# Expert weights moved as whole matrices of 4 MB through four slots, in place of halves of 2 MB through nine places

## The chip, the core and the metric

The kernel runs on one core of one Trainium2 chip. The metric is the device time in microseconds, the median of several executions. A profile of one execution goes with it.

## What is computed

One layer of an encoder: x has 256 rows of 2048 float32 values. Attention comes first (two head groups, each normalised, then an output projection and a layer norm), then a mixture of experts in which every row goes to one of 4 groups and to 2 of the 8 experts in it:

```python
g_idx = top_1(softmax(x @ w_group + b_group))
e_idx = top_2((x @ w_router + b_router)[g_idx])
for gi in range(N_GROUPS):                      # 4 groups of 8 experts
    h = silu(x @ w_gate[gi]) * (x @ w_up[gi])   # 2048 -> 512, each expert
    y = y + (h * gate[:, gi]) @ w_down[gi]      # 512 -> 2048
x = layer_norm(alpha * x + y, ln2_g, ln2_b)
```

Each of the 32 experts has three matrices (gate, up, down) of 4 MB in float32, 403 MB (402.7 million bytes) in all, and all of them are read.

## The kernel before

**Order of the work.** The input projection, the 32 heads, the output projection and the first layer norm run from 0 to about 403 us. Then the router picks the experts, and the expert loop runs from about 429 us to 1354 us. A short second layer norm and the store of the output end the kernel.

**The expert loop.** The rows that chose an expert are gathered in blocks of 32. `blocks` holds each expert's number of blocks (at least one) and the number of blocks ahead of it. TensorE goes through the experts in a fixed order. For each block it does gate (32 matmuls, line 1219), up (32, line 1219), the scatter of the block before into the sum (line 1202), turns of gate and up (line 1233), the gather of the next block's rows (line 1179), some small turns, and down (32 matmuls, line 1266). VectorE and ScalarE take the results out of PSUM. An expert with two blocks reads its three matrices twice, so they stay in place until its last block has read them.

**The places.** Four tensors `ring0` to `ring3` of 4 MB hold two halves each; a ninth half lies in `reg_v`, which is free after the first layer norm. `half_ring` lists the nine places, and half `k = 6 * e + j` of expert `e` goes to place `k % 9`. A half is 128 partitions with a run of 16 KB each.

**SyncE's queue.** SyncE issues all weight loads in order (`expert_half`, line 409). The first eight halves wait for the output projection to be done with the ring, the ninth for the first layer norm (`x1_ready`). From then on, half `k` waits until TensorE has read half `k - 9`, by one semaphore for each half of each matrix (`gate_begun`, `gate_filled`, `up_begun`, `up_filled`, `y_begun`, `y_filled`), counted to the end of that expert's last block:

```python
before_e, before_j = divmod(k - HALVES, EXPERT_HALVES)
...
sp.wait_ge(half_read[before_j], ends)
```

As SyncE works in order, one wait holds up all loads behind it. After the last half it issues the gain and bias of the second layer norm (lines 434 and 435) into a place that was given back.

**TensorE's waits.** Ahead of each half's 16 matmuls TensorE waits for that half to land (`half_landed`), six waits in a block.

Of the kernel before, what the change touches and what calls it, by code (L numbers as in the profile page):

```python
# [36 lines left out]
EXPERTS = GROUPS * EPG  # L37
# [5 lines left out]
NEG = -1e30  # L43

SLOTS = 4
HALVES = 2 * SLOTS + 1
EXPERT_HALVES = 6
PARTS = 4
PC = KC // PARTS
# [3 lines left out]
OUT_UNITS = D // 512  # L53
SPLIT_UNITS = IN_UNITS + OUT_UNITS
# [29 lines left out]
def build(nc, x, w_in, rel_bias_a, sinks_b, gain_a, gain_b, w_out, ln1_g, ln1_b, w_group, b_group,  # L84
# [12 lines left out]
    with ctx:  # L97
# [69 lines left out]
        ye_hi = reg_q_r[:, 2048:2560]  # L167
        ye_lo = reg_q_r[:, 2560:3072]
        half_ring = [ring[slot][:, h * UNIT // 2:(h + 1) * UNIT // 2] for slot in (2, 3, 0, 1) for h in range(2)]
        half_ring.append(reg_v[:, 0:4096])  # L170
        ln2_gb = half_ring[EXPERTS * EXPERT_HALVES % HALVES].rearrange("p (w d) -> p w d", w=2)
        squares = half_ring[(EXPERTS * EXPERT_HALVES + 1) % HALVES][:, 0:D]
        slot_gate = small[:, 56:57]
# [7 lines left out]
        part_read = sem("part_read")  # L181
# [125 lines left out]
        def expert(e):  # L307

            return e // GROUPS + e % GROUPS * EPG

        def half_place(e, j):
            return (e * EXPERT_HALVES + j) % HALVES

        def half_count(e, j):

            return ((e * EXPERT_HALVES + j) // HALVES + 1) * 16

# [69 lines left out]
        @block.sync  # L387
        def _(sp):
            def x_half(half):
                cols = slice(half * D // 2, (half + 1) * D // 2)  # L390
                sp.dma_start(x_sb[:, :, cols], x_v[:, :, cols]).then_inc(x_landed[half], 16)

            x_half(0)
            for k in range(SPLIT_UNITS):
                u = IN_ORDER[k] if k < IN_UNITS else k - IN_UNITS
                src = (win_v if k < IN_UNITS else wout_v)[:, :, u * 512:(u + 1) * 512]
                if k == 1:
                    sp.wait_ge(ext_built, 1)
                    sp.dma_start(ext_dram.ap().rearrange("(a h) n -> h a n", a=2), ext_sb).then_inc(ext_stored, 16)
                for q in range(PARTS):  # L400
                    if k >= 2:
                        sp.wait_ge(part_read, (k - 2) * PARTS + q + 1)
                    sp.dma_start(raw_part(k, q).rearrange("p (c n) -> p c n", n=512), src[:, q * PC:(q + 1) * PC, :]
                                 ).then_inc(part_landed[k % 2][q], 16)
                    if k == 0 and q == 0:
                        x_half(1)

            def expert_half(e, j):
                sp.dma_start(half_ring[half_place(e, j)], half_src[j][expert(e)]
                             ).then_inc(half_landed[half_place(e, j)], 16)  # L410

            half_read = (gate_begun, gate_filled, up_begun, up_filled, y_begun, y_filled)
            ends = None
            for e in range(EXPERTS):
                for j in range(EXPERT_HALVES):
                    k = e * EXPERT_HALVES + j
                    if k < 2 * SLOTS:
                        sp.wait_ge(part_read, (SPLIT_UNITS - (1 if k < SLOTS else 0)) * PARTS)
                    elif k < HALVES:
                        sp.wait_ge(x1_ready, OUT_UNITS)  # L420
                    else:
                        before_e, before_j = divmod(k - HALVES, EXPERT_HALVES)
                        if k == HALVES:
                            sp.wait_ge(blocks_ready, 1)
                        if before_j == 0:
                            ends = sp.value_load(blocks[0:1, EXPERTS + before_e + 1:EXPERTS + before_e + 2], min_val=1, max_val=64)
                        sp.wait_ge(half_read[before_j], ends)
                    expert_half(e, j)

            ends = sp.value_load(blocks[0:1, 2 * EXPERTS - 1:2 * EXPERTS], min_val=1, max_val=64)
            sp.wait_ge(up_filled, ends)
            sp.dma_start(ln2_gb[:, 0, :], ln2_g.broadcast_to([P, D])).then_inc(ln2_landed, 16)
            sp.dma_start(ln2_gb[:, 1, :], ln2_b.broadcast_to([P, D])).then_inc(ln2_landed, 16)

            for j in range(OUT_UNITS):
                cols = slice(j % 2 * D // 2, (j % 2 + 1) * D // 2)
                sp.wait_ge(y_final, j + 1)
                sp.dma_start(out_v[:, j // 2, cols], acc[:, j // 2, cols]).then_inc(out_stored, 16)  # L440
            sp.wait_ge(out_stored, 16 * OUT_UNITS)
# [541 lines left out]
        def _(pe):  # L983
# [221 lines left out]
            for e in range(EXPERTS):  # L1205
                nb = pe.value_load(blocks[0:1, e:e + 1], min_val=1, max_val=BLOCKS)
                g0 = pe.value_load(blocks[0:1, EXPERTS + e:EXPERTS + e + 1], min_val=0, max_val=64)
                with pe.Fori(0, nb) as b:
                    n = g0 + b


                    for m, begun, filled in ((0, gate_begun, gate_filled), (1, up_begun, up_filled)):
                        pe.wait_ge(ye_split if m else xeT_ready, n + 1)
                        for h, read in ((0, begun), (1, filled)):
                            pe.wait_ge(half_landed[half_place(e, 2 * m + h)], half_count(e, 2 * m + h))
                            w = half_view(e, 2 * m + h, FE)
                            for c in range(2):
                                for q in range(QUARTERS):
                                    ins = p.matmul(ps[q * BLOCK:(q + 1) * BLOCK, m, :],  # L1219
                                                   xeT[:, 2 * h + c, q * BLOCK:(q + 1) * BLOCK], w[:, c * 4 + q, :],  # L1220
                                                   start=h == 0 and c == 0, stop=h == 1 and c == 1)
                            ins.then_inc(read, 1)


                    pe.wait_ge(sum_added, n * 2 + 2)
                    scatter(0, ye_hi, 4, True)
                    scatter(0, ye_lo, 4, False).then_inc(sum_filled, 1)

                    def folded(m, bank, in_sb, filled):

                        pe.wait_ge(in_sb, n + 1)
                        for c in range(FC):
                            ins = p.matmul(ps[:, bank, c * BLOCK:(c + 1) * BLOCK], gu[:, m, c * P:(c + 1) * P],  # L1233
                                           fold[:, :], start=True, stop=True)
                        ins.then_inc(filled, 1)

                    folded(0, 0, gate_sb, gateT_filled)
                    pe.wait_ge(picked, n + 2)
                    select()
                    pe.wait_ge(sum_added, n * 2 + 3)  # L1240
                    scatter(1, ye_hi, 4, True)
                    scatter(1, ye_lo, 4, False).then_inc(sum_filled, 1)


                    pe.wait_ge(up_sb, n + 1)
                    pe.wait_ge(placed, n + 1)
                    for t in range(TILES):
                        ins = p.transpose(ps[:, 1, t * P:(t + 1) * P], place[:, t, :, :].rearrange("p q n -> p (q n)"),
                                          ident[:, :])
                    for t in range(TILES):  # L1250
                        ins = p.matmul(ps[:, 1, TILES * P:TILES * P + 1], place[:, t, :, :].rearrange("p q n -> p (q n)"),  # L1251
                                       ones[:, 0:1], start=t == 0, stop=t == TILES - 1)
                    ins.then_inc(place_turned, 1)
                    folded(1, 3, up_sb, upT_filled)
                    pe.wait_ge(xg_ready, n + 2)
                    turn_selected()


                    pe.wait_ge(placeT_ready, n + 1)
                    pe.wait_ge(h_ready, n + 1)  # L1260
                    for h, read in ((0, y_begun), (1, y_filled)):
                        pe.wait_ge(half_landed[half_place(e, 4 + h)], half_count(e, 4 + h))
                        wd = half_view(e, 4 + h, D)
                        for c in range(2):
                            for j in range(4):
                                ins = p.matmul(ps[j * BLOCK:(j + 1) * BLOCK, 1, :], hT[:, 2 * h + c, :],  # L1266
                                               wd[:, c, j * 512:(j + 1) * 512],
                                               start=h == 0 and c == 0, stop=h == 1 and c == 1)
                        ins.then_inc(read, 1)
# [33 lines left out]
```

## Time and profile before

| What | Value |
|---|---|
| median of 3 runs | 1372.65 us (1371.53 to 1377.34) |
| the profiled execution | 1375.4 us, its span 1373.7 us |
| TensorE busy | 1120.3 us, 82% of the span |
| mean granted clock of TensorE | 0.907 |
| HBM read | 470.11 MB, 344 GB/s over the span |

The span runs from the first to the last instruction of the profile, and all times in the rows below count from its start. A row of the timeline merges several instructions (xN); in square brackets stands the idle time ahead of them and what ended it. The granted clock is a share of TensorE's full speed, so 0.50 is the lower of its two levels, 1.2 GHz, and 1.00 the upper, 2.4 GHz. A DMA share of 1.00 means that all 16 DMA engines were busy.

### The profile page before, as it was taken

What the parts mean: (1) busy time and instruction counts of PE and PEld (TensorE: products, weight loads), DVE (VectorE), ACT (ScalarE), POOL (GpSimd) and SP (SyncE); (2) the same over time, 40 slices, a digit from 0 to 9 for tenths busy, and PEclk for the clock granted to TensorE, in tenths of its full rate; (3) what the DMA queues carried; (4) which work ended last, traced back from release to release, by engine and by line L of the source; (5) the groups of instructions that cost most, each with busy time, mean ns of one, the idle gap of its engine ahead of it and who ended that gap; (6) DMA issues with size and microseconds to landing.
All of it is one profiled execution on the core that took longest, in us unless ns stands there. A gap on an engine that the chain in (4) does not pass through costs nothing.

```text
span 1373.7 us, 21385 instructions
## 1 busy us (share of the span) xinstructions
PE 1120.3 (82%) x8267; PEld 621.5 (45%) x8267; DVE 568.8 (41%) x869; ACT 293.8 (21%) x492; POOL 120.6 (9%) x327
## 2 busy tenths in 40 slices
PE   7999999989976977667976886797676777669974
PEld 7998998868842422222432332242222222223421
DVE  6544444774443532223542342353222333225526
ACT  5434334784123100100100110110010100011112
POOL 2000000100001110000110010011000011001100
PEclk9999999999997978888999898999878888989997
DMA  9755554135494999999999999999999999996995
GB/s 357 237 184 192 191 180 150 63 125 200 158 403 183 427 427 428 427 427 428 427 427 428 427 427 430 427 427 427 428 427 427 428 427 427 427 427 295 387 427 226
DMA packets 63161, 473.63 MB, mean 345 GB/s; under 512 B 8880, under 2 KB 8944, under 8 KB 37744
## 3 DMA queue, kind: packets, MB, share of 16 engines
q1 hardware_dynamic: 56560, 463.54, 81.8%
q10 hardware_dynamic: 5376, 4.81, 1.1%
q0 software_dynamic: 1152, 4.19, 0.9%
q8 instruction: 61, 1.00, 0.3%
q14 instruction: 12, 0.10, 0.0%
HBM read 470.11 MB, written 2.15 MB: 344 GB/s over the span
## 4 chain that ended last, share of the span: by engine, by line
PE 48%; DMA 48%; DVE 3%; ACT 1%; issue 0%; DVEq 0%; SPq 0%; ACTq 0%; POOL 0%; POOLq 0%
DMA ring<-in_w_up 27%; DMA ring<-in_w_gate 21%; PE ps L1219 10%; PE ps L999 7%; PE ps L1001 7%; PE ps L1000 7%; PE ps L1266 4%; PE ps L1179 2%; PE ps L1233 2%; PE ps L1202 1%; PE ps L1071 1%; PE ps L1078 1%; PE ps L1070 1%; PE ps L990 1%; DMA reg_x<-in_x 1%; PE ps L1142 1%
## 5 line engine op out<-in xcount | busy, mean ns | idle before, releaser
L1219 PE MATMUL ps<-ring,reg_q 128*32 128x512 f32 x2144 | 325.1, 742 | 185.1 <-DMA ring<-in_w_gate 97.1
L1219 PEld LDWEIGHTS ps<-ring,reg_q 128*32 128x32 f32 x2144 | 76.2, 123 | 412.9 <-issue 243.3
L930 DVE COPY reg_q<-ps 128x512 f32<-128x512 f32 x37 | 39.0, 1053 | 497.3 <-PE ps L1219 497.3
L726 DVE TENSOR_TENSOR ring_r<-ring,ring_r 128x2048 fp32r<-128x2048 f32 x52 | 117.8, 2290 | 98.4 <-ACT ring_r L555 98.3
L555 ACT CAST ring_r<-ring 128x2048 fp32r<-128x2048 f32 x52 | 98.6, 1916 | 135.2 <-DMA ring<-in_w_in 83.5
L999 PE MATMUL ps<-reg_t_r,ring_r 128*128 128x256 f32 x416 | 117.8, 283 | 0.0
L1001 PE MATMUL ps<-reg_t_r,ring_r 128*128 128x256 f32 x416 | 117.7, 283 | 0.0
L1000 PE MATMUL ps<-reg_x_r,ring_r 128*128 128x256 f32 x416 | 117.7, 283 | 0.0
L1266 PE MATMUL ps<-ring,work 128*32 128x512 f32 x1008 | 115.8, 595 | 1.1
L678 ACT COPY reg_q<-ps 128x512 f32<-128x512 f32 x37 | 38.7, 1045 | 241.2 <-PE ps L1219 241.2
L953 DVE TENSOR_TENSOR reg_x<-ps,reg_x 128x2048 f32<-128x2048 f32 x37 | 84.4, 2281 | 0.0
L934 DVE TENSOR_TENSOR reg_x<-ps,reg_x 128x2048 f32<-128x2048 f32 x37 | 84.1, 2273 | 0.2
L999 PEld LDWEIGHTS ps<-reg_t_r,ring_r 128*128 128x128 f32 x416 | 79.9, 192 | 0.1
L1000 PEld LDWEIGHTS ps<-reg_x_r,ring_r 128*128 128x128 f32 x416 | 79.9, 192 | 0.0
L1001 PEld LDWEIGHTS ps<-reg_t_r,ring_r 128*128 128x128 f32 x416 | 79.9, 192 | 0.0
L1233 PE MATMUL ps<-fold,reg_q 128*128 128x32 f32 x592 | 79.2, 278 | 0.0
L1233 PEld LDWEIGHTS ps<-fold,reg_q 128*128 128x128 f32 x592 | 72.0, 192 | 14.8 <-issue 14.8
L1179 PE MATMUL ps<-reg_t,pick 128*32 128x512 f32 x608 | 74.8, 611 | 3.6 <-POOL pick L514 3.6
L680 ACT ACTIVATE work<-ps 128x128 f32<-128x128 f32 x37 | 10.3, 277 | 311.7 <-PE ps L1233 311.7
L685 ACT ACTIVATE reg_q_r<-ps,small 128x512 fp32r<-128x512 f32 x37 | 25.4, 687 | 218.4 <-PE ps L1266 218.4
L518 POOL COPY pick_gate<-work 128x2 f32 x37 | 6.9, 185 | 716.4 <-PE ps L1251 716.4
L1266 PEld LDWEIGHTS ps<-ring,work 128*32 128x32 f32 x1008 | 34.7, 109 | 57.5 <-issue 55.8
(210 smaller groups left out, 1397.3 us busy)
## 6 DMA issues: line engine op xcount, KB each, us to landing
ring<-in_w_gate SPq DMA_DIRECT2D x64, 2048.0 KB, 37.6
ring<-in_w_down SPq DMA_DIRECT2D x54, 2048.0 KB, 40.3
ring<-in_w_up SPq DMA_DIRECT2D x53, 2048.0 KB, 40.3
ring<-in_w_in SPq DMA_DIRECT2D x36, 1024.0 KB, 5.0
reg_v<-in_w_up SPq DMA_DIRECT2D x11, 2048.0 KB, 40.3
reg_v<-in_w_down SPq DMA_DIRECT2D x10, 2048.0 KB, 41.0
ring<-in_w_out SPq DMA_DIRECT2D x16, 1024.0 KB, 5.1
reg_v<-ext_dram POOLq DMA_DIRECT2D x8, 512.0 KB, 4.0
```

The source lines that it names most:

```text
L555: a.copy(hi_part(k, q), raw_part(k, q)).then_inc(part_hi, 1)
L726: v.tensor_tensor(lo_part(k, q), raw_part(k, q), hi_part(k, q).bitcast(f32), ALU.subtract).then_inc(part_split, 1)
L930: v.tensor_copy(gu_turned[:, 1], ps[:, 1, :].rearrange("p (m c) -> p m c", c=FC)).then_inc(up_sb, 1)
L934: v.tensor_tensor(acc[:, 0, :], ps[:, 4:8, :].rearrange("p j f -> p (j f)"), acc[:, 0, :], ALU.add).then_inc(sum_added, 1)
L953: v.tensor_tensor(acc[:, 1, :], ps[:, 4:8, :].rearrange("p j f -> p (j f)"), acc[:, 1, :], ALU.add).then_inc(sum_added, 1)
L999: p.matmul(out_, fh, mh, start=first, stop=False)
L1000: p.matmul(out_, fh, ml, start=False, stop=False)
L1001: return p.matmul(out_, fl, mh, start=False, stop=last)
L1179: ins = p.matmul(ps[q * BLOCK:(q + 1) * BLOCK, 2, :], pick[:, t, :], x1p_by_step[:, q], start=t == 0, stop=t == TILES - 1)
L1219: ins = p.matmul(ps[q * BLOCK:(q + 1) * BLOCK, m, :], xeT[:, 2 * h + c, q * BLOCK:(q + 1) * BLOCK], w[:, c * 4 + q, :], start=h == 0 and c ...
L1233: ins = p.matmul(ps[:, bank, c * BLOCK:(c + 1) * BLOCK], gu[:, m, c * P:(c + 1) * P], fold[:, :], start=True, stop=True)
L1266: ins = p.matmul(ps[j * BLOCK:(j + 1) * BLOCK, 1, :], hT[:, 2 * h + c, :], wd[:, c, j * 512:(j + 1) * 512], start=h == 0 and c == 0, stop= ...
```

## The change

A load now brings a whole matrix of 4 MB with runs of 32 KB, into one of four slots. Matrix `k = 3 * e + m` goes to slot `k % 4` of (2, 3, 0, 1), and waits until TensorE has read the whole of matrix `k - 4` in the last block of its expert. The place in `reg_v` is no longer used. TensorE waits once for each matrix, and the semaphores `gate_begun`, `up_begun` and `y_begun` are still raised, but no load waits for them. The second layer norm's gain and bias wait for `y_filled` of expert 30 in place of `up_filled`, as the slot that they use has changed.

```diff
@@ -43,7 +43,7 @@
 NEG = -1e30
 
 SLOTS = 4
-HALVES = 2 * SLOTS + 1
+HALVES = 2 * SLOTS
 EXPERT_HALVES = 6
 PARTS = 4
 PC = KC // PARTS
@@ -167,7 +167,6 @@
         ye_hi = reg_q_r[:, 2048:2560]
         ye_lo = reg_q_r[:, 2560:3072]
         half_ring = [ring[slot][:, h * UNIT // 2:(h + 1) * UNIT // 2] for slot in (2, 3, 0, 1) for h in range(2)]
-        half_ring.append(reg_v[:, 0:4096])
         ln2_gb = half_ring[EXPERTS * EXPERT_HALVES % HALVES].rearrange("p (w d) -> p w d", w=2)
         squares = half_ring[(EXPERTS * EXPERT_HALVES + 1) % HALVES][:, 0:D]
         slot_gate = small[:, 56:57]
@@ -405,32 +404,30 @@
                     if k == 0 and q == 0:
                         x_half(1)
 
-            def expert_half(e, j):
-                sp.dma_start(half_ring[half_place(e, j)], half_src[j][expert(e)]
-                             ).then_inc(half_landed[half_place(e, j)], 16)
-
-            half_read = (gate_begun, gate_filled, up_begun, up_filled, y_begun, y_filled)
+            def expert_matrix(e, m):
+                k = e * 3 + m
+                sp.dma_start(ring[(2, 3, 0, 1)[k % SLOTS]][:, :], (gate_v, up_v, down_v)[m][expert(e)]
+                             ).then_inc(half_landed[half_place(e, 2 * m)], 16)
+
+            matrix_read = (gate_filled, up_filled, y_filled)
             ends = None
             for e in range(EXPERTS):
-                for j in range(EXPERT_HALVES):
-                    k = e * EXPERT_HALVES + j
-                    if k < 2 * SLOTS:
-                        sp.wait_ge(part_read, (SPLIT_UNITS - (1 if k < SLOTS else 0)) * PARTS)
-                    elif k < HALVES:
-                        sp.wait_ge(x1_ready, OUT_UNITS)
+                for m in range(3):
+                    k = e * 3 + m
+                    if k < SLOTS:
+                        sp.wait_ge(part_read, (SPLIT_UNITS - (1 if k < 2 else 0)) * PARTS)
                     else:
-                        before_e, before_j = divmod(k - HALVES, EXPERT_HALVES)
-                        if k == HALVES:
+                        before_e, before_m = divmod(k - SLOTS, 3)
+                        if k == SLOTS:
                             sp.wait_ge(blocks_ready, 1)
-                        if before_j == 0:
+                        if before_m == 0 or k == SLOTS:
                             ends = sp.value_load(blocks[0:1, EXPERTS + before_e + 1:EXPERTS + before_e + 2], min_val=1, max_val=64)
-                        sp.wait_ge(half_read[before_j], ends)
-                    expert_half(e, j)
-
-
-
-            ends = sp.value_load(blocks[0:1, 2 * EXPERTS - 1:2 * EXPERTS], min_val=1, max_val=64)
-            sp.wait_ge(up_filled, ends)
+                        sp.wait_ge(matrix_read[before_m], ends)
+                    expert_matrix(e, m)
+
+
+
+            sp.wait_ge(y_filled, ends)
             sp.dma_start(ln2_gb[:, 0, :], ln2_g.broadcast_to([P, D])).then_inc(ln2_landed, 16)
             sp.dma_start(ln2_gb[:, 1, :], ln2_b.broadcast_to([P, D])).then_inc(ln2_landed, 16)
 
@@ -1211,8 +1208,8 @@
 
                     for m, begun, filled in ((0, gate_begun, gate_filled), (1, up_begun, up_filled)):
                         pe.wait_ge(ye_split if m else xeT_ready, n + 1)
+                        pe.wait_ge(half_landed[half_place(e, 2 * m)], half_count(e, 2 * m))
                         for h, read in ((0, begun), (1, filled)):
-                            pe.wait_ge(half_landed[half_place(e, 2 * m + h)], half_count(e, 2 * m + h))
                             w = half_view(e, 2 * m + h, FE)
                             for c in range(2):
                                 for q in range(QUARTERS):
@@ -1258,8 +1255,8 @@
 
                     pe.wait_ge(placeT_ready, n + 1)
                     pe.wait_ge(h_ready, n + 1)
+                    pe.wait_ge(half_landed[half_place(e, 4)], half_count(e, 4))
                     for h, read in ((0, y_begun), (1, y_filled)):
-                        pe.wait_ge(half_landed[half_place(e, 4 + h)], half_count(e, 4 + h))
                         wd = half_view(e, 4 + h, D)
                         for c in range(2):
                             for j in range(4):
```

## Rows read from the trace of the kernel before

**Rows 1.** The page's forty slices: TensorE's busy tenths, DMA share, GB/s.

```profile
PE   7999999989976977667976886797676777669974
...
DMA  9755554135494999999999999999999999996995
GB/s 357 237 184 192 191 180 150 63 125 200 158 403 183 427 427 428 427 427 428 427 427 428 427 427 430 427 427 427 428 427 427 428 427 427 427 427 295 387 427 226
```

**Rows 2.** The page's chain that ended last, shares by line.

```profile
DMA ring<-in_w_up 27%; DMA ring<-in_w_gate 21%; PE ps L1219 10%; PE ps L999 7%; PE ps L1001 7%; PE ps L1000 7%; PE ps L1266 4%; PE ps L1179 2%; PE ps L1233 2%; PE ps L1202 1%; PE ps L1071 1%; PE ps L1078 1%; PE ps L1070 1%; PE ps L990 1%; DMA reg_x<-in_x 1%; PE ps L1142 1%
```

**Rows 3.** TensorE's waits, 430 to 1354: total us, times, longest us.

```profile
PE ps L1219 <- DMA ring<-in_w_gate: 97.1, 44, 2.9
PE ps L1219 <- DMA ring<-in_w_up: 87.1, 40, 3.1
```

**Rows 4.** Busy time by stretches: ends, length, engines, clock, DMA share, GB/s.

```profile
429.00:434.00 5.00, 4.59 (x24) 1.19 (x28) 0.36 (x1) 0.00 (x0) 0.00 (x0) 0.50 0.00 0
434.00:1256.50 822.50, 630.90 (x4932) 235.16 (x4928) 288.02 (x352) 82.94 (x128) 88.70 (x224) 0.88 1.01 427
1256.50:1264.50 8.00, 8.00 (x77) 3.11 (x70) 3.37 (x4) 1.35 (x2) 0.00 (x0) 1.00 0.46 195
1264.50:1273.80 9.30, 9.27 (x91) 4.61 (x90) 5.60 (x8) 1.27 (x2) 2.77 (x7) 1.00 0.04 9
1274.00:1347.00 73.00, 62.87 (x536) 25.16 (x530) 30.38 (x37) 9.21 (x14) 7.29 (x17) 0.93 1.00 425
```

**Rows 5.** SyncE's issues in order: start, us to the last one's end.

```profile
403.21 0.33 SPq L409 DMA_DIRECT2D reg_v<-in_w_up  x1
433.11 0.33 SPq L409 DMA_DIRECT2D ring<-in_w_up  x1
435.96 2.04 SPq L409 DMA_DIRECT2D ring<-in_w_down  x2
...
1223.20 49.90 SPq L409 DMA_DIRECT2D ring<-in_w_up  x2
```

**Rows 6.** TensorE in order of time, experts 8, 28, 31: start, us.

```profile
660.38 7.08 PE L1219 MATMUL ps<-ring,reg_q 128*32 128x512 f32 x64
...
1226.03 2.66 PE L1219 MATMUL ps<-ring,reg_q 128*32 128x512 f32 x16 [2.88 <-DMA ring<-in_w_gate]
...
1240.62 3.59 PE L1219 MATMUL ps<-ring,reg_q 128*32 128x512 f32 x16 [2.88 <-DMA ring<-in_w_up]
...
1253.96 3.64 PE L1219 MATMUL ps<-ring,reg_q 128*32 128x512 f32 x32
1257.39 1.93 PE L1219 MATMUL ps<-reg_v,reg_q 128*32 128x512 f32 x16
...
1270.79 3.64 PE L1219 MATMUL ps<-ring,reg_q 128*32 128x512 f32 x32
...
1339.91 3.49 PE L1219 MATMUL ps<-ring,reg_q 128*32 128x512 f32 x16 [2.87 <-DMA ring<-in_w_up]
1343.34 0.74 PE L1202 MATMUL ps<-reg_q_r,w_route_r 32*128 32x512 f32 x8
...
1349.73 3.64 PE L1266 MATMUL ps<-ring,work 128*32 128x512 f32 x32
```

**Rows 7.** DMA in 640:1250, 12:38 and 1365:1368: packets, MB, engines' share.

```profile
DMA packets 17911, 260.82 MB, mean 428 GB/s; under 512 B 1992, under 2 KB 1992, under 8 KB 1992
...
q1 hardware_dynamic: 17884, 260.38, 100.4%
...
q1 hardware_dynamic: 4485, 8.87, 93.3%
...
q1 hardware_dynamic: 288, 1.05, 86.3%
```

**Rows 8.** The stretches from 389 to 400, columns as in rows 4.

```profile
389.00:395.00 6.00, 0.08 (x1) 0.09 (x2) 5.41 (x13) 0.41 (x2) 0.00 (x0) 0.94 0.88 341
395.00:400.00 5.00, 5.00 (x17) 2.96 (x18) 4.93 (x8) 1.35 (x3) 0.00 (x0) 0.50 1.00 429
```

## The prediction

> **What bounds the kernel now.** I read the page's forty slices first [rows 1]: from slice 14 on the DMA engines are in the top digit and move 427 to 430 GB/s, except in slices 37 and 38 and at the end, while TensorE has free tenths. So the last two thirds of the time are a stream of expert weights. The chain says the same: half of the span is DMA of expert weights [rows 2], and TensorE's own waits in the expert loop are nearly all for weights, none longer than 3.1 us [rows 3]. Cutting the loop into stretches makes the stream exact [rows 4]: no bytes from 429 to 434; share 1.01 from 434 to 1256.5; share 0.46 for 8 us, when some of the sixteen engines have run dry and the slowest have not; share 0.04 for the 9.3 us to 1273.8; then share 1.00 until the weights end. A matrix has landed only when its slowest engine is done, so the slowest engines set the end. Anything that starts the stream later, leaves more bytes for it or dries it out moves the end; what TensorE does inside a wait does not.
>
> SyncE's issues tell why it dries out [rows 5]. Nine halves are on chip or on the way before the first expert is read, the ninth issued at 403.21. The tenth goes out at 433.11, when TensorE has read the first gate half. From 1223.20 on two issues are 49 us apart. TensorE's rows show what holds it [rows 6]: expert 28 has three blocks, started at 1226.03, 1253.96 and 1270.79, and its gate half is given back only in the third. I call an expert's number from the order of its weights. There are 37 blocks for 32 experts; experts 8, 12 and 16 have two each (the 64 matmuls at 660.38 that wait for nothing are expert 8's second [rows 6]), and through these three the stream of before never runs dry [rows 4].
>
> **Units.** From 434.0 to 1264.5 the slowest engines move halves 9 to 176, 168 of them: 830.5/168 = 4.94 us each, 9.89 a matrix. Thirty-two gate, up or down matmuls take 3.43 us at the upper clock (1253.96 to 1257.39), sixteen 3.6 at the lower, so 32 take 7.2. From the end of up to the start of down is 6.39 (1343.34 to 1349.73). A block with nothing to wait for is 16.83 (1253.96 to 1270.79) [rows 6]. From an issue into an empty queue to the first bytes: 433.11 to 434.0, 0.9; with the 0.26 from TensorE's last read to the issue, 1.2 [rows 4, 5].
>
> **The change, part by part.**
>
> *First issue.* The first slot comes back when the whole gate of expert 0 is read, not its first half. SyncE's row for that moment is 435.96, against 433.11 [rows 5]: **+2.85 us** on the start of the stream.
>
> *No ninth place.* Four matrices are prefetched, not nine halves; one half more goes through the stream after its start: **+4.94**. Before that start it costs nothing, since all of it ends in the gap ahead of 429.
>
> *Half as many DMAs and runs.* 92 matrices are streamed. Mean time of one run on an engine: 17,884 packets less 1,992 increments is 15,892 runs of 16 KB in 1.004 x 16 x 610 us, 616.6 ns; of 2 KB (8.87 MB, 4,331 runs, 0.933 x 16 x 26 us), 89.6 ns; of 4 KB stores, 256 runs in 0.863 x 16 x 3 us, 162 ns [rows 7]. The line through 2 and 16 KB has 14.3 ns a run that doesn't grow with it, through 4 and 16 KB 10 ns. A matrix has 16 runs on each engine now and 8 after: 8 x 14.3 = 0.114 us a matrix at most, 10.5 over 92; nothing if the longer run is cut on its way. No row shows 32 KB. I take **-6.0**, since the loads and stores of short runs were not alone on the engines, and keep 0 to -10.5 for the range. A matrix is then 9.82.
>
> *Waits of TensorE.* Three waits a block in place of six; gate starts one half later than it could. What hides that is the 9.82 us to the next matrix: reading takes 3.43 to 7.2. Two matrices stand in the queue while one is read, so in a one-block expert the stream stays fed, and giving back late costs nothing. That cover is gone in three places.
>
> *Two-block experts.* Count from the landing of their gate, G. Up lands at 9.82, down at 19.64, the next gate at 29.5, and there the stream is dry unless the first slot is back. The wait before up is now some 3 to 6 us. After one of 6 us the clock stood on the lower level (0.50) through the next 5 us of work [rows 8]; after 2.88 us sixteen matmuls took 2.66 or 3.59 [rows 6], 1.72 being the pace of the upper clock. So up takes 3.43 to 7.2; I take 4.8. Down starts at 9.82 + 4.8 + 6.39 = 21.0, block 2's gate is read at 21.0 + 3.43 + 3.43 = 27.9, and bytes follow at 29.1: in time by 0.4. With up at 7.2 it is 31.5, 2.0 late. I take 0.4 each, **+1.2** for three; range 0 to 6.
>
> *Expert 28.* Only one matrix beyond its own three is queued, where one and a half were. Its third gate is read one block later: 27.9 + 16.83 + 1.2 = 45.9, against the dry point 29.5: 16.4 us idle (15.1 if up is fast and down's landing decides, 18.8 if slow). Before: 9.3 [rows 4]. **+7.1**, range 5.8 to 9.5. After it the queue never empties: the next releases follow by 3.43, and down's by 3.43 + 6.39 + 3.43 = 13.3, well inside two queued matrices.
>
> *The end.* The last up is read whole after it lands: 4.8 + 6.39 = 11.2 against down's landing at 9.8. Before, down started at 1349.73 just as the chain from 1339.91 came free [rows 6]. **+1.4**, range 0 to 3.8. What follows down is as before. The second norm's tables now wait for y of expert 30 in place of its up; they stand behind the last matrix in SyncE's order either way, and that wait ends while about two matrices are still to come, so it costs nothing.
>
> *Sum:* 2.85 + 4.94 - 6.0 + 1.2 + 7.1 + 1.4 = **+11.5 us**; the ends are +3.1 and +27. The profiled execution took 1375.4 us (span 1373.7), 2.75 above the median of the three runs shown; against that median the sum gives 1384.2, and I say 1384.5.
>
> **Rivals.** *The clock falls at every wait* (slower still). Longer waits put most up reads at the lower level: up 7.2 throughout, 6 us at the two-block experts, +9.5 at expert 28, +3.8 at the end: 2.85 + 4.94 - 6.0 + 6 + 9.5 + 3.8 = +21, 1394. For it: the 0.50 after 6 us without matmuls [rows 8]. Against it: the set of 2.66 after 2.88 us was only partly slow.
> The Trainium skill, page TensorE: Matmul & The Clock Gate, section HAM oscillation, says that bursts shorter than the DMA wait ahead of them start each time on the slow clock; the sets of 2.66, 3.59 and 3.49 us, each after a wait of 2.9, agree in part [rows 6].
>
> *The longer run does nothing.* If 32 KB is moved as two pieces of 16, the -6.0 falls away: +17.5, 1390. The nearest row, 616.6 ns against the 602 of bytes alone, doesn't say.
>
> *The stream itself speeds up* (not slower). Bytes alone, on the slope of 36.8 ps/B, would take 8 x 16,384 x 0.0368 = 4.83 us a half, and the slowest engines take 4.94. If the difference goes by DMA and run, halving them gives half of it back, 0.11 a matrix, which is the bound above. If longer runs also rid the slow engines of what holds them back, a matrix takes 9.66, 92 x 0.23 = 21 us less in place of 6: -3.5, 1369. The change breaks even at 9.70 a matrix. For it: some engines ended 8 us earlier than others [rows 4]. Against it: engines with a share of 1.01 have no pause between DMAs to give back.
> The Trainium skill, page DMA: Bandwidth & Descriptors, section Anatomy of one DMA, puts about 2 us on every DMA besides its bytes; were these paid one after another, 91 fewer would give back an estimated 182 us. The stretch at share 1.01 doesn't agree [rows 4]: queued transfers hide it here.
>
> **How the numbers follow.** About 0.5% (7 us) is what a measurement of this kernel can tell from no change. Forecast, +7 to +17: 0.52. No gain from the run: 0.13. Slow clock, about +21: 0.17. Faster stream: 0.15, split into 0.11 within 7 us of no change and 0.04 below it. Rest, of either sign: 0.03. Slower is the first three less the 0.04 in which small terms leave the sum under 7, and 0.01 of the rest, 0.79; same 0.11 + 0.04 + 0.01 = 0.16; faster 0.04 + 0.01 = 0.05. The likeliest case alone is 1379.5 to 1390; the range takes in the bounds of clock and run and the upper half of the fast stream: 1375 to 1400.
>
> **What would show it.** First expert issue after the prefetch near 436; share 1.00 between; no bytes for about 16 us at expert 28 (not 9), under 2 at experts 8, 12 and 16; a matrix each 9.8 us; waits of TensorE up to about 6 us, half as many; down of expert 31 starting about 1 us after it lands. A matrix in 9.7 or less, or idle stretches after one-block experts, would make the prediction wrong.

## The result, and the profile after

The changed kernel takes **1394.92 us** (median of 4 runs, 1392.84 to 1395.46) against 1372.56 of the kernel before: ratio **1.0153 [1.0127, 1.0179]**, 22.4 us slower. The forecast was 1384.5, with a range of 1375 to 1400. The profiled execution took 1395.46 (span 1393.8); the profiled one of before stood 2.8 us above its median, so the two spans differ by only 20.1. The ledger below is a sum of the parts of these 20.1 us.

The page's slices of the kernel after, as in [rows 1]:

```profile
PE   7999999989968776767977877796767767679864
...
DMA  9855553145475999999899999999999999994994
GB/s 359 239 185 195 182 182 129 62 152 199 200 295 209 430 428 434 429 430 430 375 436 429 389 434 434 430 396 427 433 432 429 431 432 433 427 431 176 432 435 184
```

The same stream, with three new dents (375, 389, 396 GB/s) and a deeper hole (176 against 295 in [rows 1]). Between them it is a little faster: 427 to 436 GB/s against 427 to 430.

TensorE's waits in the expert loop, as in [rows 3] (total us, times, longest):

```profile
PE ps L1216 <- DMA ring<-in_w_up: 108.5, 26, 4.8
PE ps L1216 <- DMA ring<-in_w_gate: 98.0, 26, 5.5
```

52 waits in place of 93, and of 2.5 to 5.5 us where none was above 3.1, about as foretold. ([rows 3] show 84 of the 93; nine more, 16.4 us in total, were for up halves in the ninth place.) What follows one is seen in TensorE's rows at expert 8 (two blocks), expert 28 (three) and expert 31, the last (start, us, and in brackets the idle time before; compare [rows 6]):

```profile
644.46 5.34 PE L1216 MATMUL ps<-ring,reg_q 128*32 128x512 f32 x32 [4.12 <-DMA ring<-in_w_gate]
654.18 6.20 PE L1216 MATMUL ps<-ring,reg_q 128*32 128x512 f32 x32 [4.38 <-DMA ring<-in_w_up]
...
666.70 3.64 PE L1263 MATMUL ps<-ring,work 128*32 128x512 f32 x32
670.13 7.08 PE L1216 MATMUL ps<-ring,reg_q 128*32 128x512 f32 x64
...
706.48 5.34 PE L1216 MATMUL ps<-ring,reg_q 128*32 128x512 f32 x32 [2.47 <-DMA ring<-in_w_gate]
...
1239.87 5.19 PE L1216 MATMUL ps<-ring,reg_q 128*32 128x512 f32 x32 [3.09 <-DMA ring<-in_w_gate]
1249.59 5.34 PE L1216 MATMUL ps<-ring,reg_q 128*32 128x512 f32 x32 [4.52 <-DMA ring<-in_w_up]
...
1281.52 7.08 PE L1216 MATMUL ps<-ring,reg_q 128*32 128x512 f32 x64
...
1347.56 5.34 PE L1216 MATMUL ps<-ring,reg_q 128*32 128x512 f32 x32 [4.13 <-DMA ring<-in_w_gate]
1357.27 6.22 PE L1216 MATMUL ps<-ring,reg_q 128*32 128x512 f32 x32 [4.38 <-DMA ring<-in_w_up]
...
1369.82 3.64 PE L1263 MATMUL ps<-ring,work 128*32 128x512 f32 x32
```

A matrix that lands after such a wait is read in 4.9 to 6.5 us, not in 3.43: the granted clock was 0.68 in the set at 644.46 and 0.58 in the one at 654.18. The two slots that matter are given back at 673.83 and 1285.21, as SyncE's issues show:

```profile
435.08 0.33 SPq L409 DMA_DIRECT2D ring<-in_w_up  x1
...
640.40 0.33 SPq L409 DMA_DIRECT2D ring<-in_w_gate  x1
673.83 0.33 SPq L409 DMA_DIRECT2D ring<-in_w_up  x1
677.26 0.33 SPq L409 DMA_DIRECT2D ring<-in_w_down  x1
...
1236.84 0.33 SPq L409 DMA_DIRECT2D ring<-in_w_gate  x1
1285.21 0.33 SPq L409 DMA_DIRECT2D ring<-in_w_up  x1
```

And the stream in stretches (ends and length, engines, clock, DMA share, GB/s, as in [rows 4]):

```profile
669.50:673.10 3.60, 3.60 (x36) 1.26 (x32) 0.85 (x2) 0.69 (x1) 0.94 (x4) 1.00 0.23 100
673.10:674.70 1.60, 1.60 (x20) 0.63 (x16) 0.00 (x0) 0.87 (x1) 0.00 (x0) 1.00 0.00 0
793.90:794.60 0.70, 0.70 (x12) 0.32 (x8) 0.00 (x0) 0.70 (x1) 0.00 (x0) 1.00 0.00 0
913.80:914.40 0.60, 0.60 (x12) 0.28 (x8) 0.00 (x0) 0.60 (x1) 0.00 (x0) 1.00 0.00 0
1268.50:1286.00 17.50, 17.47 (x166) 7.89 (x162) 8.97 (x11) 3.32 (x5) 2.77 (x7) 1.00 0.00 0
1286.20:1366.00 79.80, 63.64 (x514) 25.90 (x509) 29.37 (x35) 8.20 (x14) 7.29 (x17) 0.89 1.00 426
```

At each of experts 8, 12 and 16 all sixteen DMA engines are dry at once for 0.6 to 1.6 us; at expert 28 for 17.5 us, against 9.3 before [rows 4]. The first row shows that they don't run dry together: at expert 8 the share had fallen to 0.23 for the 3.6 us before.

**The ledger.** TensorE's wait for a matrix ends when it lands, so between two such waits only the count of matrices and the time for each (the pace) matter. From the gate of expert 20 (1005.23) to that of expert 23 (1092.63) are nine matrices: 87.40/9 = 9.711 us each. Before, the second gate halves of the same experts are at

```profile
994.39 3.13 PE L1219 MATMUL ps<-ring,reg_q 128*32 128x512 f32 x16 [2.88 <-DMA ring<-in_w_gate]
...
1082.44 2.44 PE L1219 MATMUL ps<-ring,reg_q 128*32 128x512 f32 x16 [2.88 <-DMA ring<-in_w_gate]
```

so 88.05/9 = 9.783. Whatever a stretch takes beyond its matrices at that pace is time by which the stream is late:

| | before | after | difference |
|---|---|---|---|
| to the gate of expert 3 (second half before: 490.61; after: 497.27) | | | +6.7 |
| experts 8, 12, 16, gate to the gate two experts on, beyond six matrices | 0.1 + 1.6 + 0.0 | 3.8 + 3.3 + 3.5 | +8.9 |
| expert 28, gate to gate of 31, beyond nine | 11.2 | 20.3 | +9.1 |
| 84 matrices between these ends at the pace of each | 9.783 | 9.711 | -6.1 |
| gate of 31 to the end of the span | 43.6 | 46.2 | +2.6 |
| what is left | | | -1.1 |
| span | 1373.7 | 1393.8 | **+20.1** |

### The profile page after: what moved, and what is told of

Same layout as the page of the kernel before. It is cut to its first block, busy times and chain, and to the rows that moved or that the text cites. A ratio compares the mean times of both kernels' runs of the same rounds, so it can differ in the third digit from the quotient of the medians.

```text
span 1393.8 us, 21286 instructions
## 1 busy us (share of the span) xinstructions
PE 1135.7 (81%) x8267; PEld 642.2 (46%) x8267; DVE 568.1 (41%) x869; ACT 294.2 (21%) x492; POOL 120.6 (9%) x327
## 4 chain that ended last, share of the span: by engine, by line
PE 53%; DMA 43%; DVE 2%; issue 1%; ACT 0%; DVEq 0%; SPq 0%; ACTq 0%; POOL 0%; POOLq 0%
DMA ring<-in_w_up 23%; DMA ring<-in_w_gate 19%; PE ps L1216 12%; PE ps L996 7%; PE ps L998 7%; PE ps L997 7%; PE ps L1263 5%; PE ps L1176 3%; PE ps L1230 2%; PE ps L1199 2%; PE ps L987 1%; PE ps L1068 1%; PE ps L1075 1%; PE ps L1067 1%; PE ps L1182 1%; DMA reg_x<-in_x 1%
## 5 line engine op out<-in xcount | busy, mean ns | idle before, releaser
L1216 PE MATMUL ps<-ring,reg_q 128*32 128x512 f32 x2368 | 371.6, 788 | 207.3 <-DMA ring<-in_w_up 108.5
L1216 PEld LDWEIGHTS ps<-ring,reg_q 128*32 128x32 f32 x2368 | 105.2, 139 | 469.9 <-issue 468.6
L1263 PE MATMUL ps<-ring,work 128*32 128x512 f32 x1184 | 134.7, 594 | 1.1
L1263 PEld LDWEIGHTS ps<-ring,work 128*32 128x32 f32 x1184 | 41.7, 109 | 69.4 <-issue 69.4
```

The source lines that it names most:

```text
L1216: ins = p.matmul(ps[q * BLOCK:(q + 1) * BLOCK, m, :], xeT[:, 2 * h + c, q * BLOCK:(q + 1) * BLOCK], w[:, c * 4 + q, :], start=h == 0 and c ...
```

## The experiments

**Three kernels between before and after**, each with one more part of the change. The first drops the ninth place:

```diff
-HALVES = 2 * SLOTS + 1
+HALVES = 2 * SLOTS
...
-        half_ring.append(reg_v[:, 0:4096])
...
-                    elif k < HALVES:
-                        sp.wait_ge(x1_ready, OUT_UNITS)
...
-            sp.wait_ge(up_filled, ends)
+            sp.wait_ge(y_filled, ends)
```

> The kernel before with eight half places in place of nine; halves, waits and releases as before (the second norm's tables wait for expert 30's y, as their place is now another). Theory 1, the stream dries out: one half more is streamed after the start (+4.9 us), and at the three-block expert 28 the stream dries out one half earlier (+4.9); experts 8, 12 and 16 stay fed, since the gate's first half comes back about 4 us before the stream is dry. Together +9.8, 1382. Theory 2, the cost is spread over the whole stream (each transfer of the changed kernel costs more): the place is worth only the half that is no longer prefetched, +4.9, 1377.5. Theory 3, the lower TensorE clock is the cause: the waits here are as short as before, so no more than theory 2 gives.

Measured: 1381.66, ratio 1.0064 [1.0050, 1.0077], 9.3 above the kernel before on that chip (1372.36). The second adds that TensorE waits for both halves of a matrix (down likewise):

```diff
-                        for h, read in ((0, begun), (1, filled)):
+                        for h in range(2):
                             pe.wait_ge(half_landed[half_place(e, 2 * m + h)], half_count(e, 2 * m + h))
+                        for h, read in ((0, begun), (1, filled)):
```

> The run with eight half places, and in addition TensorE waits for both halves of a matrix before its first matmul; the halves are still loaded and given back one by one. Theory 1: up is read whole after it lands, 5.3 to 6.3 us in place of about 3.5 for one half, so the end comes 2.9 later and expert 28's gate is given back about 2.5 later; the two-block experts come to the edge (0 to 0.5 each): about +6 on the run before it, 1388. Theory 2: waits cost nothing, 1377.5 to 1382. Theory 3 (clock): most of the whole loss of 22 us must appear here, since the waits are now as long as in the changed kernel: 1392 or more.

Measured: 1391.51, 1.0136 [1.0118, 1.0153], 9.9 more, where 6 was expected. The miss is at the two-block experts, put at 0 to 0.5 each. The same 15 us around expert 8, of the first kernel and then of the second:

```profile
665.00:680.00 15.00, 14.97 (x142) 6.92 (x138) 7.14 (x12) 2.64 (x4) 2.69 (x7) 1.00 0.99 414
```

```profile
665.00:680.00 15.00, 14.97 (x139) 5.88 (x139) 7.91 (x8) 2.64 (x4) 1.82 (x6) 1.00 0.83 341
```

The second is nowhere there without bytes for more than 0.1 us, and yet the share falls: some of the sixteen engines run out of work before the slot comes back. The third gives matrices back whole, so that it lacks of the change only the one transfer and its 32 KB runs:

```diff
-            half_read = (gate_begun, gate_filled, up_begun, up_filled, y_begun, y_filled)
+            half_read = (gate_filled, gate_filled, up_filled, up_filled, y_filled, y_filled)
```

> The run with whole landing, and in addition both halves of a matrix are issued when the whole old matrix is read. It differs from the changed kernel in one point: two transfers of 2 MB with runs of 16 KB in place of one of 4 MB with runs of 32 KB. Theory 1: first issue 2 us later; the three two-block experts run dry, about 2.5 each with the restart; expert 28 1.7 later: +10 to +12 on the run before it, 1399. It is then 5 to 7 us slower than the changed kernel, which is what the longer runs give back (9.72 us a matrix against 9.79 in the traces, 92 times). Theory 2: the longer transfers are what costs, so this kernel is faster than the changed one, 1385 or less. If runs make no difference at all: 1395.

Measured: 1397.2, 1.0188 [1.0169, 1.0206], 5.7 more, where 10 to 12 was expected. The stretch without bytes at expert 28 grows by steps; here is that stretch of the first, the second and the third kernel:

```profile
1263.60:1275.80 12.20, 12.17 (x118) 6.00 (x114) 8.68 (x11) 1.55 (x3) 2.78 (x7) 1.00 0.00 0
```

```profile
1267.40:1283.20 15.80, 15.77 (x150) 7.25 (x146) 8.97 (x11) 2.47 (x4) 2.77 (x7) 1.00 0.00 0
```

```profile
1271.00:1288.00 17.00, 16.97 (x162) 7.72 (x158) 8.98 (x11) 2.80 (x5) 2.77 (x7) 1.00 0.00 0
```

The ledger's stretches, taken of all five profiles in the same way (us):

| kernel | median | first issue | two-block experts late | expert 28 late | of it dry | gate of 31 to its down |
|---|---|---|---|---|---|---|
| before | 1372.4 | 433.11 | 1.7 | 11.2 | 9.3 | 19.6 |
| eight places | 1381.7 | 431.95 | 1.5 | 15.0 | 12.2 | 19.7 |
| whole landing | 1391.5 | 431.57 | 7.1 | 18.0 | 15.8 | 21.3 |
| whole release | 1397.2 | 431.20 | 11.0 | 19.3 | 17.0 | 21.9 |
| after | 1394.9 | 435.08 | 10.6 | 20.3 | 17.5 | 22.3 |

So waiting for a whole matrix costs 5.6 at the two-block experts, 3.0 at expert 28 and 1.6 at the end: 10.2. The medians differ by 9.9, the two profiled executions by 8.6. Giving back whole adds 3.9 + 1.3 + 0.6 = 5.8 (5.7, and 5.4 between the profiled executions). Its cost at the start doesn't show, because TensorE's first gate and up ran at the upper clock in that profile (7.07 us, 9.7 in the kernel after). That is also why the step from it to the kernel after is only -2.3: the stream of the latter starts 3.9 later.

**One block for each expert**, before and after alike: the stream without its three- and two-block experts, whose rows beyond the first 32 are left out.

```diff
-            v.tensor_scalar(cnt_col[0:EXPERTS, 1, 0:1], cnt_col[0:EXPERTS, 0, 0:1], 1.0, None, ALU.add).then_inc(block_cnt, 1)
+            v.tensor_scalar(cnt_col[0:EXPERTS, 1, 0:1], cnt_col[0:EXPERTS, 0, 0:1], 0.0, 1.0, ALU.mult, ALU.add).then_inc(block_cnt, 1)
```

> The kernel before with every expert's block count set to 1 (rows of an expert beyond its first 32 are left out: in experts 8, 12, 16 and 28). No expert holds its weights for a second block. Theory 1 (the stream dries out): its only dry stretch, 9 to 10 us at expert 28, falls away: 1362 to 1364. Theory 2 (a cost spread over the stream): the same for this kernel.

> The changed kernel with every block count set to 1 (the same rows left out). Theory 1: all four dry stretches fall away, 18.7 us at expert 28 and 10 at the three two-block experts with the late landing behind each restart, less some 2 to 5 us by which the slowest engines then stay behind to the end: 1366 to 1371, that is 3 to 8 us above the kernel before with one block, from the half that is no longer prefetched (+4.9), the later first issue (+2), the end (+2 to 3) and the longer runs (-6.5). Theory 2: the loss stays, 1380 or more, 18 to 22 above the kernel before with one block.

Measured: 1361.44 and 1365.01, ratios 0.9915 [0.9898, 0.9932] and 0.9935 [0.9918, 0.9951] to the kernel before. Without those four experts the change costs 3.6 us and not 22, and no stretch is dry. Late returns in one-block experts cost nothing; the other 19 us arise at four experts.

**What the long run gives.** The same edit on the third kernel (two transfers of 2 MB, 16 KB runs), and the one-block kernel after with each slot in two separate pieces of 16 KB (one transfer of 4 MB, 16 KB runs):

```diff
-                sp.dma_start(ring[(2, 3, 0, 1)[k % SLOTS]][:, :], (gate_v, up_v, down_v)[m][expert(e)]
+                sp.dma_start(slot_at[k % SLOTS], (gate_v, up_v, down_v)[m][expert(e)].rearrange("p (h x) -> p h x", h=2)
```

> The kernel with whole landing and whole release, but two transfers of 2 MB a matrix with runs of 16 KB, and with every block count set to 1 (the same rows left out). Against the changed kernel with one block it has only the shorter runs and twice the transfers. If 9.72 against 9.79 us a matrix holds without the dry stretches: 6 to 7 us slower than that, 1373 to 1377. If the 2.3 us between the two kernels with all blocks is all there is: 2 to 3 slower.

> The changed kernel with every block count set to 1 (rows of experts 8, 12, 16 and 28 beyond their first 32 are left out), and with each slot made of two pieces of 16 KB that lie apart: one transfer of 4 MB a matrix as in the changed kernel, but in runs of 16 KB as before. Compared with the changed kernel at one block (1365.0, one transfer, runs of 32 KB) and with two transfers of 16 KB runs (1371.9). If the 6.8 us between those come from the length of the runs: 1371 to 1373. If from the number of transfers: 1364 to 1366.

Measured: 1371.85, 0.9985 [0.9974, 0.9995], and 1373.18, 0.9996 [0.9984, 1.0008]: both 7 to 8 us slower than the long run. The weight queue from 640 to 1250, first with long runs, then two transfers, then one transfer of short runs (packets, MB, engines' share):

```profile
q1 hardware_dynamic: 9003, 262.31, 100.0%
```

```profile
q1 hardware_dynamic: 17872, 260.35, 100.4%
```

```profile
q1 hardware_dynamic: 16894, 260.41, 100.4%
```

All three keep the engines full; in the same 610 us the long runs bring 1.9 MB more. Halving the transfers at equal run length gives nothing (1373.18 against 1371.85), so it is the run. It is worth 6.8 and 8.2 us in the medians. In the three profiled executions (1365.01, 1369.22, 1373.42) it is 4.2 and 8.4, and with their first issues (432.40, 431.12, 433.88) allowed for 5.5 and 6.9.

**Is it the clock?** A control with the counts of blocks written into TensorE's program, and the same with dummy matmuls in the waits of the experts from 3 on, but for those behind a multi-block one: 20 ahead of up, 18 ahead of the next gate.

```diff
+            def warm(count):
+                for _ in range(count):
+                    p.matmul(ps[:, 3, P:2 * P], ident[:, :], ones[:, :], start=True, stop=True)
...
+                if e >= 3 and e - 1 not in BLOCKS_OF:
+                    warm(18)
...
+                        if m and b == 0 and e >= 3 and e - 1 not in BLOCKS_OF:
+                            warm(20)
```

> The changed kernel, with TensorE's block counts of this input (two for experts 8, 12, 16, three for 28) written into its program in place of the loop over a loaded count; a control for a later run that adds work by expert. All theories: as the changed kernel, 1395, within 4 us.

> The changed kernel with block counts written in, and with TensorE kept at work in its waits: 20 matmuls of 128 columns between gate and up and 18 ahead of the next expert's gate, into columns of a bank that nothing reads, in all experts but the first three and those behind an expert of several blocks. Theory 1 with the clock as the reason for the late reads: up takes 3.4 us in place of 5.3 to 6.2; the two-block experts give gate back before the stream is dry (-2 to -2.7 each), expert 28 gives back 2 to 2.5 earlier, and the end comes 2.9 earlier: 12 less than the control, 1382. If the dry stretches do not hang on the clock: 1394. If the added matmuls run past the landings: later than the control.

Measured: 1394.31, 1.0150 [1.0131, 1.0169], and 1392.17, 1.0132 [1.0112, 1.0153], the latter from 1388.0 to 1393.9 and far from the 1382 expected. The dummies did what they should; up at expert 8 of the kernel with them:

```profile
648.29 4.73 PE L1205 MATMUL ps<-ones,ident 128*128 128x128 f32 x40
...
654.42 3.64 PE L1225 MATMUL ps<-ring,reg_q 128*32 128x512 f32 x32 [1.40 <-DMA ring<-in_w_up]
```

3.64 where the kernel after has 6.20, and a mean granted clock of 0.975 in place of the control's 0.891. Up of expert 31 is then read in time: down starts at 1362.50, 9.97 after up (12.55 in the kernel after). But at expert 28 bytes stay away for 16.0 us all the same, and from one up to the one two experts on, experts 8, 12 and 16 still lose 1.6, 2.3 and 1.7 us beyond six matrices (3.8, 3.3 and 3.5 in the kernel after). This profiled execution took 1388.12, where the control's took 1394.14; the medians differ by 2.1. The same dummies on the whole-landing kernel, with the counts written in as well:

> The run with whole landing (eight half places, loads and releases by halves, TensorE waits for whole matrices; 1391.5), with block counts written in and the same added matmuls between gate and up and ahead of the next gate as in the run with warm waits. If the 9.9 us that whole landing cost (1381.7 to 1391.5) come from the lower clock after the longer waits: up is read in 3.4 us, as long as one half took at the lower clock, and the time falls to 1382 to 1384. If they come from the wait itself (nothing of a matrix can be read before all of it is there): 1390 to 1392. Half of each: 1387.

Measured: 1387.98, 1.0100 [1.0086, 1.0114], 3.5 below 1391.51; the dry stretch is 14.0 for 15.8. So the slow clock behind the waits is worth 2 to 4 us in the medians, and not the 12 that were expected; between the profiled executions of the first pair it is 6. The dummies are not free: the expert loop then fetches more instructions (434 to 1340: fetches, MB, share), the whole-landing kernel first, then with dummies:

```profile
q8 instruction: 39, 0.64, 0.3%
```

```profile
q8 instruction: 58, 0.95, 0.4%
```

What these cost was not measured by itself, so the clock's share may be more.

**Expert 28 alone.** The kernel after with no expert above two blocks (expert 28's rows beyond 64 are left out):

```diff
-            v.tensor_scalar(cnt_col[0:EXPERTS, 1, 0:1], cnt_col[0:EXPERTS, 0, 0:1], 1.0, None, ALU.add).then_inc(block_cnt, 1)
+            v.tensor_scalar(cnt_col[0:EXPERTS, 1, 0:1], cnt_col[0:EXPERTS, 0, 0:1], 1.0, 1.0, ALU.min, ALU.add).then_inc(block_cnt, 1)
```

> The changed kernel with block counts cut to 2, so that expert 28 has two blocks in place of three (its rows beyond 64 are left out); the three two-block experts stay. Theory 1: the stream is dry at expert 28 by 17.7 us less one block of 16.8, so about 1 us, and the landing behind it is late by 2 to 3 as at the other three: 16 less than the changed kernel, 1378 to 1380. If the dry stretch at expert 28 is hidden by something else: 1390 or more.

Measured: 1376.82, 1.0013 [0.9998, 1.0027], 18 below the kernel after. Expert 28 with two blocks behaves like experts 8, 12 and 16; its gate, that of expert 30 and the dry stretch between:

```profile
1238.61 5.22 PE L1216 MATMUL ps<-ring,reg_q 128*32 128x512 f32 x32 [3.07 <-DMA ring<-in_w_gate]
...
1300.26 5.11 PE L1216 MATMUL ps<-ring,reg_q 128*32 128x512 f32 x32 [2.95 <-DMA ring<-in_w_gate]
```

```profile
1267.30:1268.00 0.70, 0.70 (x12) 0.30 (x8) 0.00 (x0) 0.70 (x1) 0.00 (x0) 1.00 0.00 0
```

61.65 us for six matrices: 3.4 late, with 0.7 without bytes. The third block costs the 16.8 of a block and little else.

No version that takes all rows beat the kernel before. One with nine places and one transfer wherever two places adjoin was not tried.

## Why the prediction was right in its sign and short by ten

The chain of causes held, but for one step, which carries most of the gap: the sum of +11.5 came out as +20.1 (22.4 in the medians).

- **The stream sets the end.** Right: share 1.00 between the dry stretches, and the ledger, which counts nothing but matrices and lateness, closes to 1.1 us.
- **First issue +2.85, no ninth place +4.94.** Together 7.8, measured 6.7: the issue came 1.97 later, as TensorE's loop began 0.68 earlier and its first gate and up took 9.71 in place of 9.91. With eight places the kernel lost 9.3: the half matrix, and 3.8 of what I had put down to expert 28. (The 4.94 for a half, read over 830 us, holds some delays that are told of below; at the pace of the ledger it is 4.89.)
- **Runs -6.0.** Right in size: -6.1 in the ledger, 6.8 and 8.2 in the one-block kernels. It goes by run: 0.072 us a matrix is 9 ns for each of the eight runs that an engine is spared, near the 10 ns from 4 and 16 KB and below the 14.3 from 2 and 16 KB [rows 7]; "the longer run does nothing" and "the stream speeds up" (9.66 a matrix) both fall, though 9.71 is barely above the 9.7 that I had named as a sign against the forecast.
- **Late returns in one-block experts cost nothing.** Right: 3.6 us and no dry stretch.
- **Two-block experts +1.2: the step that failed.** It measured +8.9, outside the stated 0 to 6. I had the stream dry at G + 29.5 and bytes back at G + 29.1, "in time by 0.4". At expert 8 up was read in 6.20 and not 4.8, so the issue came at 673.83, G + 29.4, and bytes about 0.9 later; and they had ended at 673.1, G + 28.6, since a matrix takes 9.7 and its last bytes come before the landing that TensorE sees. At experts 12 and 16 up took 5.34, and bytes stayed away for 0.7 and 0.6. The larger part is a term that I didn't have. I counted only the time in which all engines are dry, and the loss begins before the last of them is. The three stretches are 2.9 us long, and the landings right behind them are 6.9 us late; in the whole-landing kernel, which is never dry for more than 0.1 us there, they are 2.7 late. The rest of the lateness is told of below.
- **Expert 28 +7.1.** Measured +9.1: 17.5 without bytes where I had 16.4 (up took 5.34, and bytes had ended at G + 28.6), and 2.8 us of lateness beyond that stretch, 1.9 before.
- **The end +1.4.** Measured +2.6: the last up took 6.22 and not 4.8.
- **The rival "the clock falls at every wait"** gave 1394, nearly what came, but mostly by another road. It has sets at half the pace throughout (7.2); they take 4.9 to 6.5, so the clock returns during the set, and taking the slow sets away gives back 2 to 6 us, where the rival differs from the forecast by 9.5. The Trainium skill, page TensorE: Matmul & The Clock Gate, section HAM oscillation, has such bursts start each time on the slow clock; the rows of 5.34 and 6.20 after waits of 4.1 and 4.4 agree as to the start.

Where the lateness beyond the dry stretches comes from can be read from the landings, in part. These are three transfers of the kernel after, issued at 640.40, 673.83 and 677.26 (size, us to landing):

```profile
ring<-in_w_gate SPq DMA_DIRECT2D x1, 4096.0 KB, 33.1
ring<-in_w_up SPq DMA_DIRECT2D x1, 4096.0 KB, 12.1
ring<-in_w_down SPq DMA_DIRECT2D x1, 4096.0 KB, 19.4
```

They land at 673.5, 685.9 and 696.6. The first step is 2.7 us longer than a matrix at pace, of which 1.6 is the stretch without bytes and most of the rest the restart: each engine's first run took 1.6 to 2.2 us there, 1.21 at pace. At experts 12 and 16 that step is 2.1 and 2.0 too long, together 6.9 of the 10.6. The issue into the empty queue takes 12.1 us to land, 2.4 more than a matrix at pace, of which about 0.9 pass before the first bytes. The Trainium skill, page DMA: Bandwidth & Descriptors, section Anatomy of one DMA, puts about 2.0 us on a transfer besides its bytes, for one issued from GpSimd (the prediction had it for every DMA); this one, from SyncE, agrees in size. While the queue is full that cost is hidden, and a dry queue shows it.

The second step is 1.0 too long, and so is one soon after each dry stretch (1.0 to 1.5). Such steps are not peculiar to dry queues: the kernel before has four of 1.5 us in the full stream and one behind expert 28. All of them come to 7.5 us before and 8.0 after, so they hardly belong to the change, though the ledger books most of them to the multi-block experts after; the 1.6 that it books to expert 12 before is one of them too. What may cause them stands in the last section. Without them the two-block experts cost 6.9 and expert 28 8.7.

With dummies the issue at expert 12 comes early enough that no stretch is wholly dry, yet the share falls to 0.23 for a microsecond, and that expert is still 2.3 late:

```profile
789.00:790.00 1.00, 1.00 (x16) 0.32 (x8) 0.00 (x0) 0.03 (x1) 0.00 (x0) 1.00 0.23 98
```

In the whole-landing kernel, too, the first landing after each two-block expert is still 0.8 to 1.0 late. How much of this goes to the restart and how much to engines that ran out early, no run separates.

## What to carry to other kernels

Before you make a ring's places larger, find the iteration that holds its place longest, and count from a landing both when the first DMA engine runs out of work and when the first place comes back: larger places move both the wrong way, and a margin of less than a microsecond is none. Price an empty queue at the time without bytes plus what its restart adds, here 1.1 to 1.4 us. A longer run gave 0.7% on the pace of a saturated stream here; coarser landing and release cost more than that, and a version with the one and without the other was not tried.

## What the runs showed that was not expected

- The first gate and up after the prefetch took 9.5 to 9.9 us in most profiles, 8.77 in those of the one-block pair and 7.07 in those of the whole-release kernel and its one-block form. That moves the start of the stream by up to 2.5 us between kernels whose edits don't touch it: a step of 2 us between two variants needs a look at that row.
- Instructions are fetched through the same DMA engines that bring the weights: 39 fetches of 16 KB in the loop of the whole-landing kernel (0.64 MB, a row of the dummy runs). Four times in the kernel before, landings step back by 1.5 us, as between 588.50 and 604.73: 16.2 us for three halves that take 14.7. It fits that beside each of its 26 fetches from 640 to 1250 one weight run took 1.08 to 1.16 us in place of 0.61, and that the whole-landing kernel with dummies, with 58 fetches, has six such steps of 1.2 us ahead of expert 28. That the fetches cause the steps, by holding up one engine, was not tested.
